# Memory keys, memory values and branch projections as split operands

### Which function is being tuned?

```python
h = rms_norm(x, norm_mix[l]); z = h @ w_in[l]
y_a = dilated_mixture_attention(z[..., OFF_AQ:OFF_AK], z[..., OFF_AK:OFF_AV], z[..., OFF_AV:OFF_R], ...)
y_b = rwkv7_time_mix(z[..., OFF_R:OFF_CQ], ...)
# inside memory_cross_attention: k, v = split(rms_norm(mem) @ w_mem_kv, 2)
y_c = memory_cross_attention(z[..., OFF_CQ:OFF_GATE], rms_norm(mem, mem_norm[l]), w_mem_kv[l], ...)
gates = sigmoid(z[..., OFF_GATE:] + b_gate[l]).reshape(b, s, N_BRANCH, d)
branches = stack([y_a, y_b, y_c], axis=2)          # each 256 tokens x 512
proj = einsum('bsnc,ncd->bsnd', branches, w_branch[l])   # 512 x 1024 each
x = x + sum(gates * proj, axis=2) @ w_out[l]
x = x + moe_ffn(rms_norm(x, norm_ffn[l]), ...)     # 32 experts, 1024 x 2048 and 1024 x 1024 each
```

### What was edited?

The memory keys and values and the branch projections use the split form: their weights go through the quarters of `w_hi` and `w_lo` (20 more quarters), their left operands get a rounded part and a rest of their own (`mem_hi`, `mem_lo`, `y_hi`, `y_lo`). A raw slot is free as soon as its last quarter is split. The rule by which a load was held back to a later stage is gone. The recurrent branch's output is written in plain form at the end of `gn2`, and split at the start of the stage `gates (1, 0)`. `token_quarters` takes the left operand as arguments; `part_quarter` knows a width of 256 columns for a quarter of `w_branch`.

```diff
+def splits(stage, arg):
+
+    if stage == "rz":
+        return [(("r", arg, h), i) for h in range(2 if arg != 3 else 1) for i in range(2)]
+    if stage in ("cq", "aq", "ak", "av"):
+        return [((stage, arg, h), i) for h in range(2) for i in range(2)]
+    if stage in ("ck", "cv"):
+        return [(("m" + stage[1], 0, h), i) for h in range(2) for i in range(2)]
+    if stage == "gates":
+        b, part = arg
+        return [(("g", b, part), 0), (("wb", b, part // 2), part % 2), (("g", b, part), 1)]
+    return []
+
+
 def quarters(stage, arg):
-
-    return {"rz": 4 if arg != 3 else 2, "cq": 4, "aq": 4, "ak": 4, "av": 4, "gates": 2}.get(stage, 0)
+    return len(splits(stage, arg))
 
 
 def weight_loads():
...
+        with ExitStack() as until_experts:
+            y_lo = []
+            for a in range(2):
+                until_experts.enter_context(nc.sbuf_tensor(f"below_y_lo{a}", [P, W], F32))
+                y_lo.append(part(f"y_lo{a}", [P, 2, T]))
         A1 = sb("A1", [P, 6, 1024])
+        with ExitStack() as until_experts:
+            mem_hi, mem_lo = part("mem_hi", [P, KC, T]), part("mem_lo", [P, KC, T])
+        with ExitStack() as until_experts:
+            until_experts.enter_context(nc.sbuf_tensor("below_y_hi", [P, 3072], F32))
+            y_hi = part("y_hi", [P, HEADS, T])
         PY = sb("PY", [P, 4096])
-        PP, yT = PY[:, 0:3072], PY[:, 3072:4096].rearrange("p (h t) -> p h t", t=T)
+        PP = PY[:, 0:3072]
...
-            def memory_tiles(kind, weight):
-
-                tiles = [claim(kind, t) for t in range(NT)]
-                for h in range(2):
-                    w = raw(pe, (weight, 0, h))
-                    for t, bank in enumerate(tiles):
-                        for k in range(4):
-                            kc = 4 * h + k
-                            ins = mm(bank[:, :], memT[:, kc, t * P:(t + 1) * P], w[:, k * W:(k + 1) * W],
-                                     start=(kc == 0), stop=(kc == KC - 1))
-                        if h:
-                            done(ins, kind)
-
...
             def ck(_):
-                for t in range(NT):
-                    for half in range(2):
-                        drained(pe, "mT", t, half)
-                memory_tiles("ck", "mk")
+                pe.wait_ge(S("mem_lo_ready"), 2 * NT)
+                token_quarters("ck", (), FIRST_QUARTER[("ck", 0)], mem_hi, mem_lo)
 
             def cv(_):
-                memory_tiles("cv", "mv")
+                token_quarters("cv", (), FIRST_QUARTER[("cv", 0)], mem_hi, mem_lo)
 
             def cq(_):
-                token_quarters("cq", (), FIRST_QUARTER[("cq", 0)])
+                token_quarters("cq", (), FIRST_QUARTER[("cq", 0)], h_hi, h_lo)
 
...
                 b, i = part
-                for c in (2 * i, 2 * i + 1):
-                    channel_quarter("gz", (b, c), FIRST_QUARTER[("gates", part)] + c - 2 * i)
-                    wb = raw(pe, ("wb", b, i // 2))
+                q0 = FIRST_QUARTER[("gates", part)]
+                for n, c in enumerate((2 * i, 2 * i + 1)):
+                    channel_quarter("gz", (b, c), q0 + 2 * n)
+                    pe.wait_ge(S("w_lo_ready"), q0 + 2)
                     if c == 0:
                         if b == 1:
                             pe.wait_ge(S("yb_ready"), 1)
                         else:
                             for t in range(NT):
                                 drained(pe, "oT", 1 if b == 2 else 2, t)
+                    hi, lo = part_quarter(w_hi, q0 + 1), part_quarter(w_lo, q0 + 1)
                     bank = claim("pj", b, c)
                     for k in range(HEADS):
-                        ins = mm(bank[:, 0:T], wb[:, k * W + c % 4 * P:k * W + (c % 4 + 1) * P], yT[:, k, :],
-                                 start=(k == 0), stop=(k == HEADS - 1))
+                        cols = slice(n * P, (n + 1) * P)
+                        mm(bank[:, 0:T], hi[:, k, cols], y_hi[:, k, :], start=(k == 0), stop=False)
+                        mm(bank[:, 0:T], hi[:, k, cols], y_lo[k // 2][:, k % 2, :], start=False, stop=False)
+                        ins = mm(bank[:, 0:T], lo[:, k, cols], y_hi[:, k, :], start=False, stop=(k == HEADS - 1))
                     done(ins, "pj")
+                    quarter_done[q0 + 1] = (Filled("pj"), ledger[("pj", (b, c))][1])
 
...
+                for i in range(2 * NT):
+                    t, half = i // 2, i % 2
+                    s = (slice(None), slice(4 * half, 4 * half + 4), slice(t * P, (t + 1) * P))
+                    dve.wait_ge(S("mem_hi_ready"), i + 1)
+                    drained(dve, "mT", t, half)
+                    tt(mem_lo[s], memT[s], mem_hi[s].bitcast(F32), ALU.subtract).then_inc(S("mem_lo_ready"), 1)
 
...
+                if g == NG:
+                    out_low(1)
...
+                    if (b, c) == (1, 0):
+                        dve.wait_ge(S("y_hi_ready"), NT + 1)
+                        for t in range(NT):
+                            dve.wait_ge(S("qkT_filled"), ledger[("akT", (NG - 1, t))][1])
+                        for a in range(2):
+                            ins = tt(y_lo[a][:, :, :], ch(gnd)[:, 2 * a:2 * a + 2, :], y_hi[:, 2 * a:2 * a + 2, :].bitcast(F32), ALU.subtract)
+                        ins.then_inc(S("yb_ready"), 1)
...
-
-                dve.wait_ge(S("pj_filled"), ledger[("pj", (2, KC - 1))][1])
-                tt(yT[:, :, :].rearrange("p a b -> p (a b)"), gnd, g_, ALU.mult).then_inc(S("yb_ready"), 1)
+                tt(gnd, gnd, g_, ALU.mult).then_inc(S("yb32_ready"), 1)
+
+            def out_low(n):
+                for t in range(NT):
+                    ps = filled(dve, "oT", n, t)
+                    dve.wait_ge(S("y_hi_ready"), t + 1 if n == 1 else NT + 2 + t)
+                    cols = slice(t * P, (t + 1) * P)
+                    for a in range(2):
+                        ins = tt(y_lo[a][:, :, cols], ps[:, 256 * a:256 * a + 256].rearrange("p (h k) -> p h k", k=P),
+                                 y_hi[:, 2 * a:2 * a + 2, cols].bitcast(F32), ALU.subtract)
+                    drain(ins, "oT")
 
...
-                    low_parts(q + (n if st in ("cq", "aq", "ak", "av") else 1) + QUARTERS - 1)
+                    low_parts(q + (n if st in ("ck", "cv", "cq", "aq", "ak", "av") else 1) + QUARTERS - 1)
...
-                    drain(copy(yT[:, :, t * P:(t + 1) * P], ps[:, :].rearrange("p (h k) -> p h k", k=P)), "oT")
+                    copy(y_hi[:, :, t * P:(t + 1) * P], ps[:, :].rearrange("p (h k) -> p h k", k=P)).then_inc(S("y_hi_ready"), 1)
 
             def gates(part):
                 b, i = part
                 n0 = ORDER_GATES.index(b) * KC
+                if part == (1, 0):
+                    act.wait_ge(S("yb32_ready"), 1)
+                    act.wait_ge(S("pj_filled"), ledger[("pj", (2, KC - 1))][1])
+                    copy(y_hi[:, :, :], gnd.rearrange("p (h t) -> p h t", t=T)).then_inc(S("y_hi_ready"), 1)
...
+            def normm(_):
+                for i in range(2 * NT):
+                    t, half = i // 2, i % 2
+                    s = (slice(None), slice(4 * half, 4 * half + 4), slice(t * P, (t + 1) * P))
+                    drained(act, "mT", t, half)
+                    copy(mem_hi[s], memT[s]).then_inc(S("mem_hi_ready"), 1)
+
...
-            for n, (name, (q, slot, _)) in enumerate(loads.items()):
+            for n, (name, slot) in enumerate(loads.items()):
                 if slot in occupant:
-
-                    old = occupant[slot]
-                    if loads[old][0] is not None:
-                        sp.wait_ge(S("w_lo_ready"), loads[old][0] + 2)
-                    elif old[0] == "wb":
-                        filled(sp, "pj", old[1], 4 * old[2] + 3)
-                    else:
-                        filled(sp, {"mk": "ck", "mv": "cv"}[old[0]], NT - 1)
+                    sp.wait_ge(S("w_lo_ready"), last_quarter[occupant[slot]] + 1)
```

More of the change, by code:

```diff
@@ L104, in quarters @@
 def quarters(stage, arg):
-    return {"rz": 4 if arg != 3 else 2, "cq": 4, "aq": 4, "ak": 4, "av": 4, "gates": 2}.get(stage, 0)
+    return len(splits(stage, arg))
 def weight_loads():
[L115 to L121, removed]
+    lasts = {"gates": 3.6, "L": 4.5, "tok": 3, "attn_s": 3, "attn_t": 3, "inv_a": 1, "inv_b": 2, "seq": 2}
@@ L122, in weight_loads @@
+    out, free, now = {}, [-9.0] * RAW, 0.0
+    for st, a in ORDER:
+        names = list(dict.fromkeys(name for name, _ in splits(st, a)))
         if st == "gates":
-            names = [("g", a[0], a[1])] + ([("wb", a[0], a[1] // 2)] if a[1] % 2 == 0 else [])
+            names.sort(key=lambda name: name[0] != "g")
         takes = lasts.get(st, quarters(st, a))
         for n, name in enumerate(names):
-            slot = free.index(min(free))
-            after, held[slot] = max(after, held[slot]), -1
@@ L128, in weight_loads @@
[L128 to L133, removed]
-            else:
-                out[name] = (q, slot, after)
```

(59 more changed lines are left out.)

### What does the profiler show before the change?

One profiled execution on the slowest core, in us unless ns is written; L12 is line 12 of the kernel. 1 busy time (PEld: TensorE's weight loads), 2 busy tenths in 40 slices (PEclk: granted clock), 3 DMA queues, 4 the chain that ended last, 5 costly groups with the idle time before them and its releaser, 6 DMA issues.

```text
span 1440.5 us, 20242 instructions
## 1 busy us (share of the span) xinstructions
PE 1305.8 (91%) x8265; PEld 714.1 (50%) x8265; DVE 501.0 (35%) x899; ACT 286.9 (20%) x585; POOL 70.3 (5%) x115
## 2 busy tenths in 40 slices
PE   5999998989899899999999889889998989888996
PEld 5847887877798443433433333333333333333332
DVE  4575445555753332322322232123221231213212
ACT  4534335433431110100100110001000110001000
POOL 0011123212000000000000000000000000000000
PEclk9999999999999999999999999999999999999998
DMA  9323333313157969999999999999999999999994
GB/s 288 118 81 125 118 119 117 118 60 118 60 175 269 403 277 429 427 427 428 427 429 428 427 429 428 429 428 429 429 427 429 429 429 429 429 429 427 428 429 196
DMA packets 69380, 465.26 MB, mean 323 GB/s; under 512 B 5678, under 2 KB 25864, under 8 KB 44616
## 3 DMA queue, kind: packets, MB, share of 16 engines
q1 hardware_dynamic: 67796, 462.48, 78.6%
q10 hardware_dynamic: 1524, 1.93, 0.5%
HBM read 463.35 MB, written 1.05 MB: 322 GB/s over the span
## 4 chain that ended last, share of the span: by engine, by line
PE 56%; DMA 30%; DVE 10%; issue 2%; ACT 1%; POOL 1%; DVEq 0%; ACTq 0%; SPq 0%; POOLq 0%
DMA ring<-in_exp_w 29%; PE bank L849 16%; PE bank L872 10%; PE bank L553 4%; PE bank L741 3%; PE bank L451 3%; PE bank L452 3%; PE bank L453 3%; PE bank L466 2%; PE bank L468 2%; PE bank L467 2%; PE bank L753 2%; DVE EA L1328 2%; PE bank L824 2%; DVE x L1303 1%
## 5 line engine op out<-in xcount | busy, mean ns | idle before, releaser
L849 PE MATMUL bank<-ring,merged 128*64 128x512 f32 x1536 | 341.5, 594 | 31.6 <-DMA ring<-in_exp_w 31.0
L1303 DVE TENSOR_TENSOR x<-x,bank 128x512 f32<-128x512 f32 x132 | 84.5, 681 | 679.6 <-PE bank L824 679.6
L849 PEld LDWEIGHTS bank<-ring,merged 128*64 128x64 f32 x1536 | 107.9, 137 | 260.2 <-issue 194.4
L872 PE MATMUL bank<-ring,EA 128*64 128x512 f32 x768 | 170.1, 595 | 24.0 <-DVE EA L1342 24.0
L1390 ACT ACTIVATE A<-bank 128x512 f32<-128x512 f32 x90 | 52.4, 598 | 478.0 <-PE bank L849 455.3
L924 DVE TENSOR_TENSOR w_lo<-ring,w_hi 128x1024 fp32r<-128x1024 f32 x78 | 97.0, 1252 | 93.0 <-ACT w_hi L1390 92.8
L872 PEld LDWEIGHTS bank<-ring,EA 128*64 128x64 f32 x768 | 53.5, 137 | 139.3 <-issue 108.5
L1390 ACT ACTIVATE w_hi<-ring 128x1024 fp32r<-128x1024 f32 x78 | 81.9, 1056 | 109.0 <-PE bank L468 67.9
L451 PE MATMUL bank<-h_hi,w_hi 128*128 128x256 f32 x304 | 91.5, 301 | 4.4 <-DVE w_lo L924 4.4
L1390 ACT ACTIVATE EA<-bank 128x512 f32<-128x512 f32 (+1 forms) x75 | 36.6, 492 | 290.5 <-PE bank L872 245.0
L452 PE MATMUL bank<-h_lo,w_hi 128*128 128x256 f32 x304 | 87.1, 287 | 0.0
(11 more groups left out here) (253 smaller groups left out, 1359.4 us busy)
## 6 DMA issues: line engine op xcount, KB each, us to landing
ring<-in_exp_w SPq DMA_DIRECT2D x144, 2048.0 KB, 31.8
PY<-in_exp_w SPq DMA_DIRECT2D x24, 2048.0 KB, 32.3
A<-in_exp_w SPq DMA_DIRECT2D x24, 2048.0 KB, 30.8
ring<-in_w_in SPq DMA_DIRECT2D x39, 1024.0 KB, 5.2
ring<-in_w_branch SPq DMA_DIRECT2D x6, 1024.0 KB, 5.4
ring<-in_w_mem_kv SPq DMA_DIRECT2D x4, 1024.0 KB, 5.2
A<-in_w_out SPq DMA_DIRECT2D x1, 2048.0 KB, 8.0
ring<-in_w_out SPq DMA_DIRECT2D x1, 2048.0 KB, 8.5
```

The costliest lines, as they stand in the source:

```text
L849: ins = mm(bank[hs, :], xgT[:, j // 2, kc, j % 2 * CAP:(j % 2 + 1) * CAP], w[:, row * 2 * D + c * W:row * 2 * D + (c + 1) * W], start=(kc ...
L872: ins = mm(YB[hs, :], actT[:, (2 * c + s) * CAP:(2 * c + s + 1) * CAP], w[:, c * D + half * W:c * D + (half + 1) * W], start=(s + c == 0), ...
L1303: tt(x[:, t, s], x[:, t, s], (C0, C1)[half][:, :], ALU.add).then_inc(S("c_added"), 1)
```

### How long did it take before?

| what | value |
|---|---|
| median of 3 runs | 1441.69 us (1441.5 to 1441.86) |
| profiled execution, its own time | 1442.26 us |
| its span | 1440.5 us |
| PE / DVE / ACT busy | 1305.8 / 501.0 / 286.9 us |
| first load of expert weights issued | 461.02 us |
| loads from 700 to 1000 us | 428 GB/s, PE busy 274.26 of 300 us |
| loads from 1000 to 1400 us | 429 GB/s, PE busy 360.52 of 400 us |
| 383 to 462 us (gate stages of two branches): PE busy | 76.78 of 79 us |
| one w_hi quarter (ACT), one w_lo quarter (DVE), mean | 1056 ns, 1252 ns |
| plain products of memory keys and values, records | 64 (two for each product) |
| plain branch projections, records | 192 (two for each product) |

### What did the forecast say?

The experts' weight stream from about 461 us was taken to set the end, so earlier shifts pass through. Memory stages +7, recurrent output less load wait +5, gate products -7.2: about 5 us, from 1441.7 to 1446 us, range 1435 to 1457.

### Did it help?

New time over old: 1.0169, so slower.

The changed kernel takes 1467.24 us (median of 4 runs, 1463.37 to 1471.22), against 1441.78 us before in the same set (4 runs, 1441.5 to 1444.75). The ratio is 1.0169, 95% interval 1.0154 to 1.0185: 1.7% slower, 25 us.

A forecast was written before the change was run, and what follows sets the result against it.

The forecast's parts named there:

- the term for the memory stages, +7 us: Memory keys and values: order delays their end to 110 to 111 us against 104.17, about 7 us lost, not 5.2 gained.
- the terms for the gate stages, +10, -5 and -7.2 us: Branch projections: some 10 us wait for the recurrent output, 5.34 us load wait gone, 7.2 us from 24 cheaper groups.
- What moves before 461 us moves the end by as much: Experts' weight stream, from about 461 us at 429 GB/s, sets the end; earlier shifts move the end equally.
- Cheaper products: TensorE: split products save 2.6 us for keys, 2.6 for values, 7.2 over 24 gate groups; together 12.4 us.
- The recurrent branch's output, +10 us less 5: Output ready at 384.9 us waits some 10 us for splitting on ScalarE, then VectorE; vanished load wait leaves about 5.
- The load wait of 5.34 us that should vanish: Load wait at 363 us: should vanish because raw weights no longer hold a slot for a whole projection.
- The strongest way to a faster kernel: Both waits hide behind other TensorE work or are ordered better; the 12.4 us come through, 1429 us; faster had 0.27.

### Why was the prediction wrong?

The main cause of the 25 us: the added splitting operations stand at late or wrong places in the in-order streams of ScalarE and VectorE, so TensorE waits for them (4.9, 8.9, 2.9 and 13.0 us), and behind the waits it works at half clock for a while. With the same operations moved to better places (the copies of the memory behind the low-rank stage's sigmoid, the keys' fourth quarter into the key normalisation, the recurrent output's split ahead of the scores) the kernel took 1445.21 us in place of 1467.24, that is, 22.0 of the 25.5 us came back; with the waits left alone and filled with throwaway products, so that the clock stayed up, 9.4 us came back. The Trainium skill, "PSUM — Partial Sum Buffer", section "Engine vs sequencer instructions", calls the queues of ScalarE and VectorE "strict FIFO"; each of the four waits behaved so: the needed operation ran only behind the ones ahead of it in its engine's order, the keys' fourth quarter, for example, from 99.1 us on, right behind the key normalisation.

- **The direction** (slower, 1446 us, range 1435 to 1457) was right, the size was not: 1467.24 us. Most of the 21 us between the two lie in the term for the memory stages, +7 us, which measured 19.1. The rest is in the terms for the gate stages, +10, -5 and -7.2 us, or -2 us in all: with keys and values in plain form again, and so with the gate stages' changes alone, the kernel was still 5 us slower than before.
- **"What moves before 461 us moves the end by as much"**: held. The first load of the experts' weights moved by 18.8 us, the span by 21.1 us; in a second trace of the same kernel by 25.9 and 26.0 us.
- **Cheaper products** (12.4 us less TensorE time): the pace is right. A group of the gate stages takes 4.30 us against 4.59 (411.32 to 415.62, against 389.85 to 394.44), 0.29 us less where 0.30 was forecast. But it reached the end only in part. From the recurrent branch's first product to the first expert load it was 76.0 us before and 74.7 us after, 1.3 us less, where 16 groups should give 4.8. The half clock at its start (3.8 us at half speed, from 405.2 to 409.0 us) does not explain it: with throwaway products in that wait the clock stayed up, and the stretch was 75.6 us. With the recurrent output split earlier it was even 78.2 us, with a w_branch load of 5.21 us on the chain. Loads of raw weights stand on the chain of waits in all these traces, the last one of w_in with 12.5 us or more, so they are the likely cause. With all three moves it was 78.0 us, and with the 2 MB load of w_out moved behind the last one of w_in as well, 76.6 us; the other load waits were in no run taken away, so the rest stays open.
- **The memory stages, +7 us for keys and values**: the step that failed. The mechanism that it named, the fourth quarter of the keys split behind the key normalisation, is there: TensorE waited 8.9 us for it. But the normalisation itself ended at 99.2 us, not 88.4, and this was missed. ScalarE makes the four rounded copies of the memory before the tanh and sigmoid of the low-rank stage, and they wait on VectorE; that starts the low-rank products 4.7 us later. At the end of that gap TensorE's clock was at half, and the products took 9.3 us and not 5.1. (In the first trace it had fallen just ahead of the gap, in a second one only within it, with the same 9.3 us; without the gap the products took 5.1 to 5.5 us.) The values ended 19.2 us late. Moving only these copies, and the subtractions that use them, gave 12.1 us; splitting the fourth quarter earlier a further 5.0 us. With keys and values in plain form again, the kernel took 1448.16 us: this part cost 19.1 us, where 7 was predicted.
- **The recurrent branch's output, +10 us less 5**: the wait was read rightly in its kind and 3 us too short, 13.0 us where some 10 was said. With its splitting ahead of the scores it was 4.7 us and the kernel 10.6 us faster by the medians. The products behind it ran at half clock up to 409 us, but the stretches given for the cheaper products do not show that this cost anything.
- **The load wait of 5.34 us that should vanish**: it is not on the chain any more, but only about half of it came through. From the start of the last group's key projection to the end of its scores' products it was 36.5 us (344.27 to 380.79) and is 33.7 us (355.31 to 389.00), 2.8 us less. And the new plan of the raw slots has waits of its own later: the last load of w_in took 12.5 us to land behind a 2 MB load, and ScalarE waited 6.0 us for it. With the 2 MB load moved behind it the time did not change by more than the runs' spread.
- **The clock** was in no term of the sum. Every product behind a wait was priced at its full-clock row. With throwaway products in the waits it came to 9.4 us, in the traces all of it by the end of the values (114.3 us, not 123.4), so it belongs to the memory stages' term. This sum overlaps with the others above, as the moved operations also keep the clock up.

The strongest way to a faster kernel (both waits hidden, 1429 us) did not come about. Even with all three moves the kernel is at 1.0024 of before (1.0008 to 1.004): the key normalisation on VectorE, which the cheaper products cannot shorten, then ends a wait of 4.9 us, the recurrent output still one of 4.7 us, and the rest is in loads. That last part is read from one trace and was not tried by itself beyond the 2 MB load.

### What carries over to other kernels?

Work added to an engine that is mostly idle (ScalarE at 20%, VectorE at 35%) is cheap only where it stands in that engine's order: follow the order from each new operation to the next one that another engine waits for, on every engine, and not only where the new data are used. Price what stands behind a new wait of TensorE at its lower clock, and add what hangs on it. A cheaper product in a stage whose end is set by another engine's chain gives nothing back.

### What did the hardware show that was not expected?

- 210 more matmuls, with no result used, made the kernel 9.4 us faster: the granted clock from 61 to 90 us, and from 383 to 412 us, went from 0.71 to 1.00. The whole gain stood by 114 us, behind the first two fillings; the third saved nothing that the trace shows.
- Behind the wait of 4.95 us all 24 low-rank products ran at about half speed, 9.3 us against 5.1, with VectorE's scans and the whole key normalisation hanging on them.
- Behind one and the same wait of 1.81 us sixteen transposes took 1.97 us in one trace of the changed kernel and 3.16 us in another: the clock fell in one and not in the other.
- These two traces differ by 4.9 us. Their waits between 123 and 370 us are the same, yet the second is 6.3 us behind at 370 us, with a granted clock of 0.89 against 1.00 from 135 to 165 us and again from 350 to 380 us.
- A plain 128x512 product takes 0.86 us (13.73 us for 16), the split form with its three 0.69 us (11.11 us for 16), a fifth less. For the four products that one quarter of the keys feeds this is 0.7 us of TensorE, while the quarter costs ScalarE 1.06 and VectorE 1.25 us.
